# The last residual addition of a transformer layer made by accumulating transfers instead of the vector engine

## The chip, the cores and the metric

The kernel runs on one core of one Trainium2 chip. A core has a matrix engine (TensorE, PE in the profile), a vector engine (DVE), a scalar engine (ACT), a general-purpose engine (GpSimd, POOL) and a queue engine (SyncE, SP). Data moves between DRAM and the on-chip memory (SBUF) by transfers on 16 DMA engines that all queues share. A transfer that SP or ACT issues is a hardware transfer; one that POOL issues is a software transfer, whose descriptors POOL writes. The metric is the device time of one execution in microseconds (us), lower is better.

## The reference

One layer of an encoder for 576 tokens (512 of a prompt, 64 of a sample), 1024 channels wide:

```python
x = x + gt1[:, None] * rms_norm(m @ w_out, g_post_mix)
h = modulate(rms_norm(x, g_pre_ffn), sh2, sc2)
f = (jax.nn.silu(h @ w_gate) * (h @ w_up)) @ w_down
x = x + gt2[:, None] * rms_norm(f, g_post_ffn)
return x, (ka, va, ki, kb, vb)
```

The last line but one is what the change touches. `rms_norm` divides each token's row by the root of the mean of its squares. So the output is the residual x plus f, times gains per channel, times one inverse root per token.

## The kernel before, in words

All activations lie transposed: channels on the 128 partitions in KC = 8 blocks, tokens along the free dimension (T = 576, in two halves of HALF = 288). The residual is the tile `x1`, [128, 8, 576]; nothing writes it between the attention part and the last lines of the kernel, while the feed-forward part only reads it early on. Every engine runs its own program, written out by hand; semaphores order them.

The last stage is the down projection. The 8 output blocks d are made one after the other by PE (L2246, the last block in two halves of the tokens, L2222). For each block the weights come in two pieces k: SP loads a piece into `rawd` (L862), ACT makes its high part `dhi` (L1260), POOL the low part `dlo` (L1378). SP issues the load of a piece of block d when POOL has made the same piece of block d-1 (semaphore `d_lo`). ACT takes each finished block out of PSUM: squares for the norm, and `ymix` = f times gain (L1108, four tiles of two blocks each). POOL adds up the squares (L1348). PE sums them over the partitions (L2231), ACT takes the root (`rms`, L1138), DVE the inverse (`rstd`, L1893).

What follows is done for token half h = 0 and then for h = 1, by DVE, with a pair of blocks i = 0 to 3 in each instruction:

```python
for i in range(pairs + 1):
    if i < pairs:
        y2 = ymix[i][:, :, c0:c1]
        v.tensor_tensor(y2, y2, r2, ALU.mult).then_inc(yr3_ready, 1)
    if i:
        y2, x2 = ymix[i - 1][:, :, c0:c1], x1[:, 2 * i - 2:2 * i, c0:c1]
        v.wait_ge(yr3_ready, pairs * h + i)
        v.tensor_tensor(x2, y2, x2, ALU.add).then_inc(x2_ready, 1)
```

The product is L1901, the addition L1905, one behind the product of the next pair. After each addition SP issues two stores, one block each, of 128 rows of 288 numbers (1152 bytes) from `x1` to the output `yT` (L867), 16 in all. SP then waits for all of them (`y_out`) and the program ends at a common barrier (L247). POOL has issued one transfer in the whole kernel, `out_v_p` early on (L1331).

Of the kernel before, what the change touches and what calls it, by code (L numbers as in the profile page):

```python
# [24 lines left out]
ALU = mybir.AluOpType  # L25
# [5 lines left out]
KC = D // P  # L31
NS, NP_ = 64, 512
T = NS + NP_
HALF = T // 2
# [211 lines left out]
def build(nc, a, o):  # L246
    with ExitStack() as ctx:  # L247
# [6 lines left out]
        def sb(name, shape, dt=F32, where=None):  # L254
            n = int(np.prod(shape[1:])) * 4
            off = where
            if where is None:
                off = at["x"]
                at["x"] += -(-n // 32) * 32
            assert off + n <= nc.sbuf_usable_end, name  # L260
            return nc.alloc_sbuf_tensor_at(name, shape, dt, offset=off), off + n
# [111 lines left out]
        x1, _ = sb("x1", [P, KC, T], F32, A0)  # L373
# [80 lines left out]
        ymix = [sb(f"ymix{i}", [P, 2, T], F32, off_y[i])[0] for i in range(KC // 2)]  # L454
# [14 lines left out]
        def sem(name):  # L469
            return ctx.enter_context(nc.semaphore(name))  # L470
# [9 lines left out]
        k_out = [sem(f"k_out{i}") for i in range(len(KTILES))]  # L480
        vp_out, vs_out = sem("vp_out"), sem("vs_out")
        y_out = sem("y_out")
        g_out = [sem(f"g_out{i}") for i in range(2)]
        g_in = [sem(f"g_in{i}") for i in range(2)]
        gate_ready = sem("gate_ready")
# [27 lines left out]
        ysq_ready, acc_ready, acc_zero = sem("ysq_ready"), sem("acc_ready"), sem("acc_zero")  # L513
        yr_ready = sem("yr_ready")
        last_full, last_out = sem("last_full"), sem("last_out")
        stat3_full, rms3_ready, yr3_ready, x2_ready = (sem("stat3_full"), sem("rms3_ready"), sem("yr3_ready"),
                                                       sem("x2_ready"))
        gg_ready = sem("gg_ready")
        f_ready, f_hi, f_lo = sem("f_ready"), sem("f_hi"), sem("f_lo")
        y7_full, stat_full, rms_ready, shift_ready = sem("y7_full"), sem("stat_full"), sem("rms_ready"), sem("shift_ready")  # L520
# [46 lines left out]
        def taken(n, who):  # L567

            return takers[:n + 1].count(who)
# [10 lines left out]
        COLS = (slice(0, HALF), slice(HALF, T))  # L580
# [8 lines left out]
        def parts_of(c):  # L589

            return (own_hi[:, :], own_lo[:, :]) if c == C_GU + 1 else (whi[:, slot(c), :], wlo[:, slot(c), :])
# [9 lines left out]
        def wait_raw(eng, c):  # L601

            eng.wait_ge(raw_in[raw_slot(c)], 16 * (c // RAW + 1))

        def raw_of(c):
            return raw[:, raw_slot(c), :]
# [30 lines left out]
        def whole(i, k):  # L637

            return N_PROD * i + (HI_FIRST.index(k) if i == 0 else k) + 1

        def made(i, k):

            return N_PROD * i + k + 1
# [42 lines left out]
        def slot_free(eng, c):  # L686

            if c >= RING:
                wait_used(eng, c - RING)
# [63 lines left out]
        def _(sp):  # L753
# [56 lines left out]
            for c in range(RAW, C_OUT + 10):  # L810
# [6 lines left out]
                i = c - AT[("wo", 0)] - 2  # L817
# [36 lines left out]
            for d in range(KC):  # L854
                for k in range(2):
# [4 lines left out]
                    else:  # L860
                        sp.wait_ge(d_lo, 2 * (d - 2) + k + 1)
                    sp.dma_start(rawd[:, k, :], a["w_d"][2 * d + k]).then_inc(down_in[k], 16)  # L862
            for h in range(2):
                for i in range(KC // 2):
                    sp.wait_ge(x2_ready, KC // 2 * h + i + 1)
                    for kc in (2 * i, 2 * i + 1):
                        sp.dma_start(o["yT"][kc][:, h * HALF:(h + 1) * HALF], x1[:, kc, h * HALF:(h + 1) * HALF])\  # L867
                            .then_inc(y_out, 16)
            sp.wait_ge(y_out, 16 * 2 * KC)
            sp.wait_ge(vp_out, 16)  # L870
            sp.wait_ge(vs_out, 16)
            for s in k_out:
# [424 lines left out]
        @block.gpsimd  # L1297
        def _(pool):
            pool.memset(cf[:, :, :], 0.0).then_inc(consts, 1)
            pool.memset(ones[:, :], 1.0).then_inc(consts, 1)  # L1300
            pool.memset(eps[:, :], EPS).then_inc(consts, 1)

            def lo(c):

                wait_raw(pool, c)
                pool.wait_ge(w_hi, c + 1)
                if c == C_GU + 1:
                    pool.wait_ge(g_out[0], 16 * KC)
                else:
                    slot_free(pool, c)  # L1310
                whole, rest = parts_of(c)
                pool.tensor_tensor(rest, raw_of(c), whole.bitcast(F32), ALU.subtract).then_inc(w_lo, 1)  # L1312


            for c in range(3):
                lo(c)
            pool.wait_ge(trig_in, 32)
            for s in SCHED:
                if s[0] == "end":
                    c = s[1]  # L1320
                    if CH[c] not in ROPE_AT:
                        lo(c + RING)
                    else:
                        r = ROPE_AT[CH[c]]
                        if r >= N_VEC:
                            turns_of(pool, c, r)
                        lo(c + RING)
                elif s[0] == "v" and s[1] == 1:

                    pool.wait_ge(pj_act, taken(tile_of[("v", 1)], "A"))  # L1330
                    pool.dma_start(o["v_p"], vt[:, 3:7, 0:VW]).then_inc(vp_out, 16)  # L1331
            for d in range(KC):
                pool.wait_ge(m_hi, d + 1)
                if d == KC // 2:
                    pool.wait_ge(g_out[1], 16 * KC)
                pool.tensor_tensor(ml[:, d, :], mt[:, :], mh[:, d, :].bitcast(F32), ALU.subtract).then_inc(m_lo, 1)
                lo(AT[("wo", d)] + RING)
            pool.memset(acc1[:, :], 0.0).then_inc(acc_zero, 1)
            pool.wait_ge(m_lo, KC)
            pool.memset(hf1[0][:, :, HALF:HX], 0.0).then_inc(pads, 1)  # L1340
            pool.wait_ge(acc_zero, 1)

            def squares(n, d, acc, sq):

                pool.wait_ge(ysq_ready, n * (KC + 2) + d + 1)
                if d:
                    pool.wait_ge(acc_ready, (N_SUM0 if n else KC - 1) + d)
                pool.tensor_tensor(acc[:, :], acc[:, :], sq, ALU.add).then_inc(acc_ready, 1)  # L1348

            def y_tile(d):  # L1350

                if d < KC - 2:
                    squares(0, d, acc1, sq1[:, d, :])

            for d in range(KC):
                if d < KC - 1:
                    lo(C_OUT + d + RING)
                y_tile(d)
            lo(C_OUT + KC - 1 + RING)

            lo(C_GU + N_STD - 1)
            for i in range(N_PAIR):
                if i:
                    pool.wait_ge(st_full, made(i - 1, 5))
                for k in POOL_LO:
                    src = operand(pool, i, k)
                    pool.wait_ge(st_hi, whole(i, k))
                    operand_free(pool, i, k)
                    pool.tensor_tensor(op_lo[k][:, :], src, op_hi[k][:, :].bitcast(F32), ALU.subtract).then_inc(st_lo, 1)  # L1369
                if i == 0:  # L1370
                    pool.memset(acc2[:, :], 0.0).then_inc(acc_zero, 1)
                    pool.wait_ge(acc_zero, 2)

            def lo_down(d, k):
                pool.wait_ge(down_in[k], 16 * (d + 1))
                pool.wait_ge(d_hi, 2 * d + k + 1)
                wait_down(pool, d - 1, k)
                pool.tensor_tensor(dlo[k][:, :], rawd[:, k, :], dhi[k][:, :].bitcast(F32), ALU.subtract)\  # L1378
                    .then_inc(d_lo, 1)

            for d in range(KC - 1):
                lo_down(d + 1, 0)
                lo_down(d + 1, 1)
                squares(1, d, acc2, sq2[d % 3][:, :])


        @block.vector
        def _(v):
# [133 lines left out]
            for s in SCHED:  # L1522
# [16 lines left out]
                elif s[0] == "osplit":  # L1539
                    for i in range(s[1], s[2]):  # L1540
                        kc = OT_ORDER[i]
                        v.wait_ge(ot_hi, i + 1)
                        v.tensor_tensor(otl[:, kc, :], oT[:, kc, :], oth[:, kc, :].bitcast(F32), ALU.subtract).then_inc(ot_lo, 1)
                elif s[0] == "v":
                    t = s[1]
                    v.wait_ge(pj_act, taken(tile_of[("v", t)], "A"))
                    link(v.tensor_scalar(wis[:, t, :], vt[:, 2 if t == 0 else 2 + t, VW:VWI], IDX_SCALE, None, ALU.mult))
                elif s[0] == "idx":
                    t, h = s[1], s[2]
# [10 lines left out]
                elif s[0] == "idxmask":  # L1560
                    t = s[1]
# [3 lines left out]
                elif s[0] == "topk":  # L1565
                    t, r = s[1], s[2]
# [6 lines left out]
                elif s[0] == "qk":  # L1573
                    u = s[1]
                    g, t, diff = unit(u)
# [15 lines left out]
                elif s[0] == "comb":  # L1591
                    u = s[1]
                    g, t, diff = unit(u)
# [17 lines left out]
                elif s[0] == "pv":  # L1611
                    u = s[1]
                    g, t, diff = unit(u)
# [276 lines left out]
            for h in range(2):  # L1890
                c0, c1 = h * HALF, (h + 1) * HALF
                v.wait_ge(rms3_ready, h + 1)
                v.reciprocal(rstd3[:, c0:c1], rms3[:, c0:c1]).then_inc(rstd_ready, 1)  # L1893
                v.wait_ge(rstd_ready, 6 + h)
                v.wait_ge(last_out, h + 1)
                r2 = rstd3[:, c0:c1].unsqueeze(1).to_broadcast([P, 2, HALF])
                pairs = KC // 2
                for i in range(pairs + 1):
                    if i < pairs:
                        y2 = ymix[i][:, :, c0:c1]  # L1900
                        v.tensor_tensor(y2, y2, r2, ALU.mult).then_inc(yr3_ready, 1)  # L1901
                    if i:
                        y2, x2 = ymix[i - 1][:, :, c0:c1], x1[:, 2 * i - 2:2 * i, c0:c1]
                        v.wait_ge(yr3_ready, pairs * h + i)
                        v.tensor_tensor(x2, y2, x2, ALU.add).then_inc(x2_ready, 1)  # L1905


        @block.tensor
# [467 lines left out]
```

## Time and profile before

| | before |
|---|---|
| median of 3 runs | 977.62 us (977.47 to 978.65) |
| the profiled execution's own time | 977.59 us |
| its span, first to last instruction | 975.8 us |
| PE busy | 926.4 us, 95% of the span |
| DVE busy | 582.8 us, 60% |
| ACT busy | 464.3 us, 48% |
| POOL busy | 340.0 us, 35% |

The profiled execution lies 0.03 us below the median of the runs, so its rows can stand for them; 1.8 us of its time lie outside the span. The busy shares are means over the whole layer: PE is busy nearly throughout, but not in the last 12 us, and those are the ones that the change touches.

### The profile page before, as it was taken

Reading aid. Unit: us, or ns where it says so; the run is one execution under the profiler, and the core shown is the slowest. Engines: PE = TensorE matmul, PEld = TensorE weight load, DVE = VectorE, ACT = ScalarE, POOL = GpSimd, SP = SyncE. Lnnn points to the kernel's source line nnn. Section 1 sums busy time; section 2 is a strip of 40 time slices with the busy share of each in tenths; the row PEclk is TensorE's granted clock in tenths of the full one; section 3 lists DMA queues with packets and bytes.
Section 4 is the critical chain, followed back from the end, with each engine's and each line's share of the span. In section 5 each row is a group of like instructions: output and inputs, shape, how many; then the busy total and the mean of one; then the engine's idle time right before and its main releaser. Section 6 shows DMA issues by size and latency. Waiting matters only on the chain. (4 is left out here: it accounts for less than half of the span.)

```text
span 975.8 us, 17662 instructions
## 1 busy us (share of the span) xinstructions
PE 926.4 (95%) x6864; PEld 878.5 (90%) x6864; DVE 582.8 (60%) x1101; ACT 464.3 (48%) x895; POOL 340.0 (35%) x193
## 2 busy tenths in 40 slices
PE   4889999999999999999999899999999999999995
PEld 1688898899998999988888789999999999999995
DVE  4767559897975333153200589999999999200006
ACT  4665334556467554353343584454444547322121
POOL 2031005555363322134444242333333331544450
PEclk9899999999999999999999999999999999999998
DMA  9841013231321013167865401232222322122202
GB/s 363 312 129 49 8 66 98 102 107 69 117 90 68 23 56 139 51 227 267 329 210 185 156 1 44 95 123 87 87 87 88 105 100 90 62 88 89 90 30 97
DMA packets 35619, 111.84 MB, mean 115 GB/s; under 512 B 4240, under 2 KB 9360, under 8 KB 35280
## 3 DMA queue, kind: packets, MB, share of 16 engines
q1 hardware_dynamic: 31152, 102.48, 30.2%
q10 hardware_dynamic: 4112, 6.93, 1.9%
q8 instruction: 55, 0.90, 0.4%
q0 software_dynamic: 272, 1.31, 0.3%
q14 instruction: 28, 0.23, 0.1%
HBM read 100.38 MB, written 10.32 MB: 113 GB/s over the span
## 5 line engine op out<-in xcount | busy, mean ns | idle before, releaser
L1312 POOL TENSOR_TENSOR wlo<-raw,whi 128x1024 fp32r<-128x1024 f32 x53 | 133.0, 2511 | 233.0 <-ACT whi L883 223.7
L1955 PE MATMUL pj<-hh,whi 128*128 128x288 f32 x544 | 124.9, 311 | 5.4 <-ACT zs L964 2.4
L1955 PE MATMUL pj<-hh,wlo 128*128 128x288 f32 x544 | 117.3, 297 | 0.0
L1955 PE MATMUL pj<-hl,whi 128*128 128x288 f32 x544 | 117.2, 297 | 0.0
L1369 POOL TENSOR_TENSOR op_lo<-ssum,op_hi 128x512 fp32r<-128x512 f32 x40 | 53.7, 1365 | 148.6 <-PE pj L2209 131.9
L1955 PEld LDWEIGHTS pj<-hh,whi 128*128 128x128 f32 x544 | 87.4, 192 | 8.2 <-issue 3.8
L1955 PEld LDWEIGHTS pj<-hh,wlo 128*128 128x128 f32 x544 | 88.3, 190 | 0.0
L1955 PEld LDWEIGHTS pj<-hl,whi 128*128 128x128 f32 x544 | 88.2, 190 | 0.0
L1200 ACT ACTIVATE op_hi<-ssum 128x512 fp32r<-128x512 f32 x80 | 50.3, 628 | 72.4 <-DVE ssum L1703 54.4
L1893 DVE RECIPROCAL rstd<-rms 128x288 f32<-128x288 f32 x2 | 3.9, 1954 | 122.3 <-ACT rms L1138 122.3
L1378 POOL TENSOR_TENSOR dlo<-rawd,dhi 128x1408 fp32r<-128x1408 f32 x14 | 46.7, 3333 | 84.4 <-ACT dhi L1260 84.4
L2246 PE MATMUL pj<-fh,dhi 128*128 128x288 f32 x308 | 66.1, 296 | 2.3 <-DVE up L1846 1.9
L2246 PE MATMUL pj<-fh,dlo 128*128 128x288 f32 x308 | 66.1, 296 | 0.0
L2246 PE MATMUL pj<-fl,dhi 128*128 128x288 f32 x308 | 65.8, 295 | 0.0
L1260 ACT ACTIVATE dhi<-rawd 128x1408 fp32r<-128x1408 f32 x16 | 22.1, 1378 | 85.2 <-PE pj L2246 85.2
L883 ACT ACTIVATE whi<-raw 128x1024 fp32r<-128x1024 f32 x53 | 55.7, 1053 | 6.5 <-ACT gz L988 5.0
L1074 ACT ACTIVATE pt<-tb 128x384 f32<-128x384 f32 (+3 forms) x60 | 26.8, 447 | 61.6 <-PE tb L2077 61.4
L2246 PEld LDWEIGHTS pj<-fh,dhi 128*128 128x128 f32 x308 | 49.5, 188 | 2.8 <-DVE up L1846 2.2
L2246 PEld LDWEIGHTS pj<-fl,dhi 128*128 128x128 f32 x308 | 49.5, 188 | 0.0
L2246 PEld LDWEIGHTS pj<-fh,dlo 128*128 128x128 f32 x308 | 49.4, 188 | 0.0
L1200 ACT ACTIVATE op_hi<-sraw 128x512 fp32r<-128x512 f32 x60 | 37.4, 624 | 11.1 <-PE pj L2209 11.1
L2093 PE MATMUL pvb<-vt,pt 128*128 128x128 f32 x312 | 41.2, 274 | 0.0
(290 smaller groups left out, 2752.6 us busy)
## 6 DMA issues: line engine op xcount, KB each, us to landing
raw<-in_w_s SPq DMA_DIRECT2D x54, 512.0 KB, 4.4
sraw<-in_w_s SPq DMA_DIRECT2D x40, 512.0 KB, 4.2
rawa<-in_w_ada SPq DMA_DIRECT2D x32, 512.0 KB, 6.2
rawd<-in_w_d SPq DMA_DIRECT2D x16, 704.0 KB, 4.0
raw<-in_w_ada SPq DMA_DIRECT2D x16, 512.0 KB, 10.3
g_raw<-gz ACTq DMA_DIRECT2D x16, 288.0 KB, 2.2
gate<-g_raw SPq DMA_DIRECT2D x8, 576.0 KB, 3.8
rawv<-in_w_v SPq DMA_DIRECT2D x8, 324.0 KB, 5.0
```

The source lines that it names most:

```text
L883: act.activation(parts_of(c)[0], raw_of(c), ACT.Copy).then_inc(w_hi, 1)
L1074: act.activation(pt[:, sets % 3, 0:NBLK[t] * P], tb[:, 0:NBLK[t] * P], ACT.Copy)\
L1200: act.activation(op_hi[k][:, :], src, ACT.Copy).then_inc(st_hi, 1)
L1260: act.activation(dhi[k][:, :], rawd[:, k, :], ACT.Copy).then_inc(d_hi, 1)
L1312: pool.tensor_tensor(rest, raw_of(c), whole.bitcast(F32), ALU.subtract).then_inc(w_lo, 1)
L1369: pool.tensor_tensor(op_lo[k][:, :], src, op_hi[k][:, :].bitcast(F32), ALU.subtract).then_inc(st_lo, 1)
L1378: pool.tensor_tensor(dlo[k][:, :], rawd[:, k, :], dhi[k][:, :].bitcast(F32), ALU.subtract)\
L1893: v.reciprocal(rstd3[:, c0:c1], rms3[:, c0:c1]).then_inc(rstd_ready, 1)
L1955: ins = mm(pj[tile % 2][:, h, 0:HALF], w[:, slot(c), b:b + P], x[:, kc, h * HALF:(h + 1) * HALF], start=(kc == first and w is whi and x is ...
L2093: ins = mm(pvb[:, at_:at_ + P], pt[:, n % 3, b * P:(b + 1) * P], vt[:, VBLK[t] + b, col:col + P], start=(b == 0), stop=(b == NBLK[t] - 1))
L2246: ins = mm(pj[tile % 2][:, h, 0:HALF], w[k][:, b * P:(b + 1) * P], x[kc][:, h * HALF:(h + 1) * HALF], start=(kc == 0 and w is dhi and x is ...
```

## The change

SP stores the residual `x1` to the output in the middle of the down projection, eight stores of one block each (576 tokens), behind the weight loads of d = 2. DVE only makes the products. POOL then issues eight accumulating transfers (four pairs of blocks for each half of the tokens), which add the product in SBUF to the residual in DRAM; `accum_op` makes the transfer read the destination, add and write. POOL's first one waits until the residual has landed (`y_base`), and each waits for its product (`yr3_ready`). The stores of SP at the end are gone.

```diff
-            for h in range(2):
-                for i in range(KC // 2):
-                    sp.wait_ge(x2_ready, KC // 2 * h + i + 1)
-                    for kc in (2 * i, 2 * i + 1):
-                        sp.dma_start(o["yT"][kc][:, h * HALF:(h + 1) * HALF], x1[:, kc, h * HALF:(h + 1) * HALF])\
-                            .then_inc(y_out, 16)
-            sp.wait_ge(y_out, 16 * 2 * KC)
+                if d == 2:
+                    for kc in range(KC):
+                        sp.dma_start(o["yT"][kc], x1[:, kc, :]).then_inc(y_base, 16)
+            sp.wait_ge(y_out, 16 * 2 * (KC // 2))
...
+            pool.wait_ge(y_base, 16 * KC)
+            for h in range(2):
+                for i in range(KC // 2):
+                    pool.wait_ge(yr3_ready, KC // 2 * h + i + 1)
+                    pool.dma_start(o["yT"][2 * i:2 * i + 2, :, COLS[h]].rearrange("k p t -> p k t"), ymix[i][:, :, COLS[h]],
+                                   accum_op=ALU.add).then_inc(y_out, 16)
...
-                pairs = KC // 2
-                for i in range(pairs + 1):
-                    if i < pairs:
-                        y2 = ymix[i][:, :, c0:c1]
-                        v.tensor_tensor(y2, y2, r2, ALU.mult).then_inc(yr3_ready, 1)
-                    if i:
-                        y2, x2 = ymix[i - 1][:, :, c0:c1], x1[:, 2 * i - 2:2 * i, c0:c1]
-                        v.wait_ge(yr3_ready, pairs * h + i)
-                        v.tensor_tensor(x2, y2, x2, ALU.add).then_inc(x2_ready, 1)
+                for i in range(KC // 2):
+                    y2 = ymix[i][:, :, c0:c1]
+                    v.tensor_tensor(y2, y2, r2, ALU.mult).then_inc(yr3_ready, 1)
```

On DVE, at the end of its program, first token half, before (a number behind a tile's name is that of its buffer: ymix_245 to ymix_248 are the four pairs, x_126 is `x1`):

```order
L1893 RECIPROCAL rstd_141<-rms_140 128x288 [waits rms3_ready,pj_act]
L1901 TENSOR_TENSOR ymix_245<-ymix_245,rstd_141 128x2x288 [waits last_out,rstd_ready]
L1901 TENSOR_TENSOR ymix_246<-ymix_246,rstd_141 128x2x288
L1905 TENSOR_TENSOR x_126<-ymix_245,x_126 128x2x288 [waits yr3_ready]
L1901 TENSOR_TENSOR ymix_247<-ymix_247,rstd_141 128x2x288
L1905 TENSOR_TENSOR x_126<-ymix_246,x_126 128x2x288 [waits yr3_ready]
L1901 TENSOR_TENSOR ymix_248<-ymix_248,rstd_141 128x2x288
L1905 TENSOR_TENSOR x_126<-ymix_247,x_126 128x2x288 [waits yr3_ready]
L1905 TENSOR_TENSOR x_126<-ymix_248,x_126 128x2x288 [waits yr3_ready]
```

The same place in the changed kernel:

```order
L1896 RECIPROCAL rstd_141<-rms_140 128x288 [waits rms3_ready,pj_act]
L1902 TENSOR_TENSOR ymix_245<-ymix_245,rstd_141 128x2x288 [waits last_out,rstd_ready]
L1902 TENSOR_TENSOR ymix_246<-ymix_246,rstd_141 128x2x288
L1902 TENSOR_TENSOR ymix_247<-ymix_247,rstd_141 128x2x288
L1902 TENSOR_TENSOR ymix_248<-ymix_248,rstd_141 128x2x288
```

The four additions are gone, and the four products stand one behind the other; the second half repeats this.

On POOL, whose program ended with the sum of squares of block 6, the changed kernel's end is this (the first half's four transfers; four like them follow for the second half):

```order
L1375 TENSOR_TENSOR dlo_242<-rawd,dhi_241 128x1408 [waits down_used,d_hi,down_in0]
L1375 TENSOR_TENSOR dlo_244<-rawd,dhi_243 128x1408 [waits pj_full,d_hi,down_in1]
L1345 TENSOR_TENSOR acc_137<-acc_137,sq_0_249 128x576 [waits acc_ready,ysq_ready]
L1386 DMA out_yT<-ymix_245 128x2x288 [waits yr3_ready,y_base]
L1386 DMA out_yT<-ymix_246 128x2x288 [waits yr3_ready]
L1386 DMA out_yT<-ymix_247 128x2x288 [waits yr3_ready]
L1386 DMA out_yT<-ymix_248 128x2x288 [waits yr3_ready]
```

Nothing of POOL's earlier work moves; the transfers come behind all of it.

On SP, the end of the program in the changed kernel, from the loads of d = 1 on:

```order
L862 DMA rawd<-in_w_d 128x1408 [waits d_lo_vec] x2
L862 DMA rawd<-in_w_d 128x1408 [waits d_lo] x2
L865 DMA out_yT<-x_126 128x576 x8
L862 DMA rawd<-in_w_d 128x1408 [waits d_lo] x10
L247 UNCONDITIONAL_BRANCH [waits k_out2,k_out1,k_out3,k_out0,k_out4,vs_out,k_out5,vp_out,y_out]
```

The eight stores of the residual now stand between the second load of d = 2 and the first of d = 3, and the 16 stores that stood behind the last load are gone.

## Rows read from the trace of the kernel before

**Rows 1.** The chain that ended last, in order of time: start, us, what.

```profile
838.91 105.44 PE pj L2246 x792
...
956.79 6.77 PE pj L2222 x51
963.57 0.49 PE pj L2231 x2
964.05 0.01 issue
964.07 0.77 PE pj L2231 x2
964.83 0.02 issue
964.86 0.51 ACT rms L1138
965.37 0.02 issue
965.39 1.97 DVE rstd L1893
967.36 0.02 issue
967.38 1.43 DVE ymix L1901 x2
968.81 0.67 DVE x L1905
...
972.15 0.67 DVEq L247
```

**Rows 2.** Timeline of DVE, last 20 us: start, us, instructions, idle time before.

```profile
957.43 1.95 DVE L1893 RECIPROCAL rstd<-rms 128x288 f32<-128x288 f32 x1 [121.75 <-ACT rms L1138]
959.42 1.43 DVE L1901 TENSOR_TENSOR ymix<-ymix,rstd 128x576 f32<-128x576 f32 x2
...
963.44 1.42 DVE L1905 TENSOR_TENSOR x<-ymix,x 128x576 f32<-128x576 f32 x2
965.39 1.95 DVE L1893 RECIPROCAL rstd<-rms 128x288 f32<-128x288 f32 x1 [0.53 <-ACT rms L1138]
...
971.40 1.42 DVE L1905 TENSOR_TENSOR x<-ymix,x 128x576 f32<-128x576 f32 x2
```

**Rows 3.** The output's transfers: the line of their issue, and from issue to landing.

```profile
L867 SPq DMA_DIRECT2D out_yT<-x x16: 332/432/456, 961.5 to 973.5; - x16
...
DMA to landing us min/median/max: 1.7/1.9/1.9
```

**Rows 4.** The program's end, line 247: duration ns, start us.

```profile
L247 SPq COMPARE_BRANCH  x1: 38/38/38, 975.4 to 975.4; - x1
...
L247 PEldq EVENT_SEMAPHORE  x1: 51/51/51, 975.8 to 975.8; - x1
```

**Rows 5.** Stretches: length, busy us (PE, PEld, DVE, ACT, POOL), clock, DMA share, GB/s.

```profile
532.00:538.00 6.00, 6.00 (x61) 4.92 (x64) 0.00 (x0) 3.49 (x6) 2.11 (x1) 1.00 1.07 354
...
973.50:974.00 0.50, 0.00 (x0) 0.00 (x0) 0.00 (x0) 0.00 (x0) 0.00 (x0) 0.50 0.85 297
974.50:975.00 0.50, 0.00 (x0) 0.00 (x0) 0.00 (x0) 0.00 (x0) 0.00 (x0) 0.50 0.82 293
```

**Rows 6.** The one software transfer: POOL's duration in ns, start; landing.

```profile
L1331 POOL DMA_DIRECT2D out_v_p<-vt x1: 832/832/832, 131.7 to 131.7; - x1
...
DMA to landing us min/median/max: 5.2/5.2/5.2
```

**Rows 7.** DMA from 130 to 140 us in 40 slices: GB/s, then the queue.

```profile
GB/s 0 0 0 66 0 0 0 0 0 0 0 0 307 369 430 430 410 348 410 430 410 369 369 410 492 62 0 0 0 0 0 0 0 0 0 0 0 0 0 0
...
q0 software_dynamic: 272, 1.31, 32.8%
```

**Rows 8.** POOL's timeline, 838 to 856 us, and its last instruction.

```profile
840.12 3.24 POOL L1378 TENSOR_TENSOR dlo<-rawd,dhi 128x1408 fp32r<-128x1408 f32 x1 [1.36 <-ACT dhi L1260]
...
849.53 3.22 POOL L1378 TENSOR_TENSOR dlo<-rawd,dhi 128x1408 fp32r<-128x1408 f32 x1 [4.79 <-ACT dhi L1260]
...
949.12 1.42 POOL L1348 TENSOR_TENSOR acc<-acc,sq 128x576 f32<-128x576 f32 x1
```

**Rows 9.** ACT's timeline in the same stage, the weight pieces of d = 2 and 3.

```profile
856.79 1.38 ACT L1260 ACTIVATE dhi<-rawd 128x1408 fp32r<-128x1408 f32 x1 [7.39 <-PE pj L2246]
...
865.55 1.38 ACT L1260 ACTIVATE dhi<-rawd 128x1408 fp32r<-128x1408 f32 x1 [5.90 <-PE pj L2246]
```

**Rows 10.** Transfer issues by line: count, KB each, median us to landing.

```profile
rawd<-in_w_d SPq DMA_DIRECT2D x16, 704.0 KB, 4.0
...
ro<-in_cache_k SPq DMA_DIRECT2D x6, 128.0 KB, 2.0
```

More of the change, by code:

```diff
@@ L482, in build @@
         y_out = sem("y_out")
+        y_base = sem("y_base")
         g_out = [sem(f"g_out{i}") for i in range(2)]
@@ L515, in build @@
         last_full, last_out = sem("last_full"), sem("last_out")
-        stat3_full, rms3_ready, yr3_ready, x2_ready = (sem("stat3_full"), sem("rms3_ready"), sem("yr3_ready"),
-                                                       sem("x2_ready"))
+        stat3_full, rms3_ready, yr3_ready = sem("stat3_full"), sem("rms3_ready"), sem("yr3_ready")
         gg_ready = sem("gg_ready")
```

## The prediction

> **What bounds the kernel now.** I read the chain of waits first, from its end. Through the down projection the chain is PE and nothing else (one stretch of 105.44 us), and PE's last matmul is followed by a tail in which one engine works at a time: the sum over partitions, the root, the inverse, four products and four additions on DVE [rows 1]. The timeline of DVE gives the sizes: the last two additions start at 971.40 and take 1.42, so DVE ends at 972.82, and a product or an addition costs 0.67 to 0.68 when it follows another [rows 1, 2]. SP's last store is issued at 973.5 and lands 1.9 later, at 975.4; there SP's wait ends, and the barrier takes the last 0.4 to 975.8 [rows 3, 4]. So only what happens between 967.38 (first product of the second half) and 975.4 can be won or lost at the end, 8.0 us, 0.8% of the time. The profiled execution took 977.59 with a span of 975.8, so 1.8 lie outside the span; the median of the runs is 977.62, and I add differences of the span to it.
>
> **What goes.** In the second half four additions leave DVE. The four products now run back to back from 967.38 and end at 967.38 + 0.75 = 968.13, 968.8, 969.5 and 970.15, against 972.82 for the last addition: 2.7 us earlier. The stores behind them go as well, with their path from DVE's end to landing, 975.4 - 972.82 = 2.6.
>
> **What comes, at the end.** Four accumulating transfers per half, each of 256 rows of 1152 bytes, 295 KB, issued by POOL. POOL is free: its last instruction ends at 950.5 [rows 8]. No accumulating transfer is in the trace, so I bound it from both sides.
>
> POOL's own share: the one software transfer took POOL 0.83 us, with 272 packets of which 16 close it, so 256 of data, the same count as here [rows 6, 7]. From its issue at 131.7 to the first slice with its data (the 13th of 0.25 us from 130, so 133.0) it takes 1.3; the data end at about 136.3, and landing at 131.7 + 5.2 = 136.9 is 0.6 later.
>
> The data's share: at the very end the stores of 1152-byte rows kept the DMA engines 0.84 busy at 295 GB/s [rows 5], which is 351 GB/s when full, and 295 KB take 0.84 us. The load of the residual, rows of the same length from DRAM, ran at 354 GB/s over six full microseconds [rows 5]: 0.83. An accumulating transfer does both, it reads DRAM and SBUF and writes DRAM.
>
> Low end: adding costs nothing, 0.84 each. Then POOL paces them, 0.83 apiece: issues at 968.2, 969.0, 969.9, 970.7; the last one's data start at 972.0 and end at 972.8, landing 973.4, span 973.8. That is 2.0 less than before: 975.6.
>
> Middle: the two readings follow each other on the DMA engines, 0.84 + 0.84 = 1.68 each. The first data come at 968.2 + 1.3 = 969.5, four transfers take 6.7, to 976.2, landing 976.8, span 977.2: 1.4 more than before, **979.0**. A slower POOL hides behind this: even at 1.66 per transfer (twice as many descriptors to write) the last issue is at 968.2 + 5.0 = 973.2, its data end at 973.2 + 1.3 + 1.68 = 976.2, the same.
>
> High end: no overlap at all, each transfer pays a landing of a small load, 2.0 [rows 10], and one of a small store, 1.9 [rows 3], 3.9 each. Then the first half doesn't finish before the second begins. It starts at 959.42 + 0.75 + 1.3 = 961.5, so the eight end at 961.5 + 8 x 3.9 = 992.7, span 993.7: 17.9 more, 995.5.
>
> I take the middle. Stores and loads of such rows overlap in this trace (stores of 1.9 us from issue to landing follow each other at the rate of full engines), which speaks against the high end; for the low end a second reading would have to be free, while one reading alone already fills the engines at 354 GB/s.
>
> The Trainium skill has a measurement that bears on this, on the page "Collectives: The Full Stack", section "The bandwidth ceiling: the fold count and why AG ≠ RS ≠ AR": a transfer that adds reads two sources through one ring and ran at 1 / 1.93 of a copy's rate. By it the estimate is 0.84 x 1.93 = 1.62 each and 978.8 in place of 979.0. No row here shows it.
>
> **What comes, in the middle.** Eight stores of 295 KB, 2.36 MB, follow the second load of d = 2 in SP's queue, at 843.4, when POOL has made the low part that this load waits for (840.12 + 3.24) [rows 8]. That load lands 4.0 later [rows 10]; the stores take 2.36 MB / 351 GB/s = 6.7, so the engines are taken until about 843.4 + 4.0 + 6.7 = 854.1. The next load, of d = 3, is issued at 849.53 + 3.22 = 852.75 [rows 8] and would land at 854.1 + 4.0 = 858.1 at the latest. ACT takes that piece at 865.55, and what it waits for there is PE [rows 9]. So 7 us of cover remain and the cost is nothing; without the cover the delay would be at most 858.1 - 856.75 = 1.4 us, once. POOL's wait on `y_base` ends around 855, a hundred us before it needs it.
>
> The first half's four products end 2.7 us earlier as well. DVE waits for PE and ACT before the second half begins (0.53 of idle time before the reciprocal was left even with the additions: they ended at 963.44 + 1.42 = 964.86, the reciprocal starts at 965.39 [rows 2]), so nothing of that moves the second half.
>
> **The rivals.** First, **adding is free** and POOL paces the transfers: the low end, 975.6. For it: engines that are not full would have room. Against it: they are full with one stream. It decides where a transfer costs under about 1.0 us; faster by more than 0.2% it is only just, since 0.2% (1.96 us, about what a measurement of this kernel can tell from no change) lies at 975.66. Chance 0.2, of which half beyond the bound.
>
> Second, **the first half blocks the second**. The second half's data can start at 969.5, the first half's at 961.5; when a transfer costs more than 8.0 / 4 = 2.0 us, on the DMA engines or on POOL, all eight run in one row and the span ends at 962.5 + 8 x. At 2.5 us this is 982.5, 6.7 more: 984.3. At 3.4, four times a store, 989.7 and 991.5. For it: a transfer that must read its destination before it writes may not stream as a store does, and the only software transfer in the trace was a plain store, so that neither POOL's nor the engines' part of an adding one has a row. Against it: nothing in the trace is that slow per row. Chance 0.27.
>
> Third, **the base stores hold up the weights**, where the engines serve stores slower than the rows say: from 7 us of extra delay on, PE waits, and each further us is one of the time; 12 us of delay would give 982 in all with the middle's tail. Chance 0.03.
>
> The forecast of 1.68 per transfer, from 1.2 to 1.95 us, gives 977.1 to 980.1; chance 0.5. Slower by over 0.2% needs 979.6 in time, that is a transfer of 1.83 us or more; I give that part of it 0.17 and the rest 0.33.
>
> **The numbers.** Predicted 979.0. Faster 0.10 (half of the first rival), same 0.33 + 0.10 = 0.43, slower 0.17 + 0.27 + 0.03 = 0.47. The range from 975.6 (low end) to 984.5 (second rival at 2.5 us) leaves out the slower part of the second rival, about 0.12, and a little below the low end, 0.05.
>
> **What would show it.** In the profile after, DVE's last product should end at about 970.2, in both halves products should stand in one row, and PE's last stretch should not move. The software queue should hold eight transfers more, with POOL at 0.8 to 1.7 us each. The step that carries all is the time from the first product of the second half to the last landing: about 8.7 us by the middle, 5.3 by the low end, over 11 by the second rival. There a first half whose data still flow at 969.5 shows the second rival; a last transfer that lands 2.7 to 3.0 after its issue shows the first. I am wrong if POOL needs over 2 us for one transfer, if the last landing comes over 4 us after the last data, or if ACT's piece at 865.55 waits for a load instead of PE.

## The result, and the profile after

| | before | after |
|---|---|---|
| median | 977.79 us of 6 runs (977.38 to 979.25) | 982.03 us of 6 runs (981.20 to 984.16) |
| ratio | | 1.0042 [1.0031, 1.0053] |
| span of the profiled execution | 975.8 us | 981.8 us |
| second inverse's start to the span's end | 10.4 us | 14.1 us |

The changed kernel is slower by 4.2 us. The profiled execution of after took 983.62 us, 1.6 above its median, and its tail also starts late: the inverse of the second half starts at 967.70, against 965.39 before [rows 2]. That part is not the change's. An operation of DVE near 800 us, ahead of everything that was changed, already starts 1.46 late (first line before, second after):

```profile
799.73 0.68 DVE L1790 TENSOR_TENSOR op_lo<-ssum,op_hi 128x512 fp32r<-128x512 f32 x1
801.19 0.68 DVE L1793 TENSOR_TENSOR op_lo<-ssum,op_hi 128x512 fp32r<-128x512 f32 x1
```

From there to the inverse it is 165.66 before and 166.51 after; the last experiment, which has no stores in the middle, has 166.52 too, and the whole rows, which have the change up to there, 165.62. So the executions are compared from that inverse on: 975.8 - 965.39 = 10.4 before, 981.8 - 967.70 = 14.1 after, 3.7 us more, which agrees with the times.

The chain that ended last, after, in order of time (start, us, what):

```profile
967.17 0.51 ACT rms L1135
967.68 0.02 issue
967.70 1.96 DVE rstd L1896
969.66 0.02 issue
969.69 0.77 DVE ymix L1902
970.46 0.29 issue
970.75 3.68 POOL out_yT L1386 x3
974.42 1.24 POOLq L247
```

In the place of seven more steps of DVE [rows 1] stands POOL. The timelines of DVE and POOL in the changed kernel show how they follow each other:

```profile
961.73 2.77 DVE L1902 TENSOR_TENSOR ymix<-ymix,rstd 128x576 f32<-128x576 f32 x4
967.70 1.95 DVE L1896 RECIPROCAL rstd<-rms 128x288 f32<-128x288 f32 x1 [3.20 <-ACT rms L1135]
969.69 2.77 DVE L1902 TENSOR_TENSOR ymix<-ymix,rstd 128x576 f32<-128x576 f32 x4
963.06 4.91 POOL L1386 DMA_DIRECT2D out_yT<-ymix  x4 [10.23 <-DVE ymix L1902]
970.75 4.91 POOL L1386 DMA_DIRECT2D out_yT<-ymix  x4 [2.77 <-DVE ymix L1902]
```

DVE does win what was expected: its four products take 2.77 and it ends at 972.46, 4.8 after the inverse's start, against 7.4 before. POOL needs 4.91 for four transfers, 1.2 each. The DMA view from 958 to 986 us, in 40 slices of 0.7, shows where the rest goes (GB/s, then the software queue's packets, MB and share of the 16 engines):

```profile
GB/s 23 0 0 0 0 0 0 0 0 25 105 151 193 95 178 155 142 173 161 199 115 125 146 173 120 156 176 160 176 191 179 69 7 0 0 0 0 0 0 0
q0 software_dynamic: 2176, 2.36, 62.2%
```

Data flow from about 965 to 980 without a gap, at 95 to 199 GB/s, where the stores before ran at 351 when the engines were full [rows 5]. That is some 15.5 us for eight transfers, 2.0 each. POOL has written its last descriptors at 975.7; SP waits until the last transfer has landed (line 247, duration in ns, start):

```profile
L247 SPq COMPARE_BRANCH  x1: 38/38/38, 981.2 to 981.2; - x1
L247 PEldq EVENT_SEMAPHORE  x1: 51/51/51, 981.8 to 981.8; - x1
```

The issues of the eight transfers show the same by their landing, 4.5 to 8.4 us against 1.7 to 1.9 of the stores [rows 3]:

```profile
L1386 POOL DMA_DIRECT2D out_yT<-ymix x8: 1202/1948/2721, 963.1 to 972.9; - x8
DMA to landing us min/median/max: 4.5/6.9/8.4
```

### The profile page after: what moved, and what is told of

It is laid out like the page before. It is cut to its first block and busy times, and to the rows that moved or that the text cites. A ratio compares the mean times of both kernels' runs of the same rounds, so it can differ in the third digit from the quotient of the medians.

```text
span 981.8 us, 17655 instructions
## 1 busy us (share of the span) xinstructions
PE 925.5 (94%) x6864; PEld 878.2 (89%) x6864; DVE 577.5 (59%) x1093; ACT 463.8 (47%) x895; POOL 349.8 (36%) x201
```

## The experiments

**Plain software stores.** One line of the changed kernel:

```diff
-                    pool.dma_start(..., ymix[i][:, :, COLS[h]],
-                                   accum_op=ALU.add).then_inc(y_out, 16)
+                    pool.dma_start(..., ymix[i][:, :, COLS[h]]).then_inc(y_out, 16)
```

> The eight transfers of POOL stay, but store instead of adding, so that the output holds only the product and the residual is left out. Theory A (the adding keeps the DMA engines busy about 2.0 us per transfer where a store takes 0.84): the data are no longer the bound, POOL paces the transfers, the end comes 5 us or more before the changed kernel's, at about 976.2 in time (975 to 977.5). Theory B (the software path, 1.2 us of POOL per transfer and 1.7 to the first data, is what costs): within 1 us of the changed kernel, 981 to 983. Theory C (the stores of the residual in the middle, or something else ahead of the tail, cost the 4 us): also 981 to 983, but with the tail shorter than in the changed kernel and PE's last matmul 2 us later than before.

Measured: 976.19 us, 0.9989 [0.9980, 0.9998] of before. The tail is 976.2 - 967.19 = 9.0 us. Its DMA view, same window and columns, and its timelines:

```profile
GB/s 23 0 0 0 0 0 0 0 211 244 309 342 336 244 0 0 0 0 0 283 257 303 349 388 105 0 0 0 0 0 0 0 0 0 0 0 0 0 0 0
q0 software_dynamic: 640, 2.36, 23.7%
967.19 1.95 DVE L1895 RECIPROCAL rstd<-rms 128x288 f32<-128x288 f32 x1 [3.21 <-ACT rms L1135]
970.24 2.89 POOL L1386 DMA_DIRECT2D out_yT<-ymix  x4 [4.77 <-DVE ymix L1901]
```

The same bytes over the same queue, issued by the same engine, in 24% of the engines' time instead of 62%, with a gap between the halves. So theories B and C fall: with plain stores in its place, and the additions left out, the tail is 1.4 us shorter than before, and it is the adding that loses 5.1. What comes with `accum_op` is more than one thing: the rows are also no longer put together (2176 packets against 640), and this run doesn't part the two. The share of the queue times the 28 us of the window is the engine time, the sum of the packets' times over 16 engines: a plain store takes 0.237 x 28 / 8 = 0.83 us per transfer, an adding one 0.622 x 28 / 8 = 2.18. This is a little more than the 2.0 us that pass, since adding packets overlap on an engine (from 976 to 979 us their share is 1.19). POOL too is shorter without it, 0.72 each instead of 1.2.

**Only the second half adds.** The first half goes back to DVE and SP, and SP stores only the second half of the residual in the middle (the lines of POOL and DVE, cut):

```diff
-            for h in range(2):
-                for i in range(KC // 2):
-                    pool.wait_ge(yr3_ready, KC // 2 * h + i + 1)
+            for i in range(KC // 2):
+                pool.wait_ge(yr3_ready, KC // 2 * 1 + i + 1)
...
+                    if i and h == 0:
+                        y2, x2 = ymix[i - 1][:, :, c0:c1], x1[:, 2 * i - 2:2 * i, c0:c1]
...
```

> The first half of the tokens is added by DVE and stored by SP as before, the second half by four accumulating transfers. Theory A (four transfers of 2.0 us behind the last products are the tail): the end moves little against the changed kernel, 0 to 1 us earlier, 981.0 to 982.0, since the second half's data start at about 2.4 us after its first product either way. Rival D (all eight in one row: the first half's transfers hold the engines when the second half starts): the second half starts 2 us or more sooner and the time falls to 980 or less.

Measured: 982.44 us (979.77 to 983.24), ratio 1.0042 [1.0029, 1.0056], with a tail of 981.1 - 967.13 = 14.0 us: the same as with all eight. Its rows:

```profile
967.13 1.95 DVE L1902 RECIPROCAL rstd<-rms 128x288 f32<-128x288 f32 x1 [0.53 <-ACT rms L1142]
969.12 2.76 DVE L1910 TENSOR_TENSOR ymix<-ymix,rstd 128x576 f32<-128x576 f32 x4
970.45 4.91 POOL L1392 DMA_DIRECT2D out_yT<-ymix  x4 [18.19 <-DVE ymix L1910]
GB/s 0 0 0 0 0 0 0 0 72 306 150 303 147 295 303 110 0 0 0 0 53 94 184 143 140 176 166 186 189 189 143 21 0 0 0 0 0 0 0 0
```

The four transfers find idle engines (GB/s are 0 until 972) and still take until 980. The end comes where theory A put it, and rival D, that the first half holds up the second, falls: four transfers alone make the tail. Their data take from 972 to about 979.8, 7.8 us.

**Only the first half adds**, the mirror image (the condition on DVE reads `h == 1`, POOL waits for products 1 to 4, SP stores the first half of the residual in the middle):

> The first half of the tokens by four accumulating transfers, the second half by DVE and SP as before. Theory A: the first half's data are through about 8 us after they start, as the second half's first store is issued, so the tail is that of the kernel before, 977.3 to 978.5 in time. Rival D: they hold the engines longer and the last stores land 2 us or more late, 979.5 or more. Theory C (the stores of the residual in the middle cost): 979.5 or more with PE's last matmul late.

Measured: 978.12 us, ratio 1.0001 [0.9990, 1.0011], tail 975.5 - 965.12 = 10.4, from this inverse on:

```profile
965.12 1.95 DVE L1902 RECIPROCAL rstd<-rms 128x288 f32<-128x288 f32 x1 [3.20 <-ACT rms L1142]
```

As theory A says: with the adding out of the last half, nothing is left of the loss, and nothing is gained either.

**The residual stored twice.** The kernel before, with the stores of the middle added:

```diff
+                if d == 2:
+                    for kc in range(KC):
+                        sp.dma_start(o["yT"][kc], x1[:, kc, :]).then_inc(y_base, 16)
+            sp.wait_ge(y_base, 16 * KC)
...
+                        if h == 0 and i == 1:
+                            v.wait_ge(y_base, 16 * KC)
```

> The kernel before with the residual's eight stores added behind the second weight load of d = 2, and everything else as it was (the output is stored over them at the end). Theory A: covered, within 0.5 us of the kernel before, 977.3 to 978.3. Theory C: 980 or more, with PE's last matmul 2 us later in the profile.

Measured: 978.69 us (976.79 to 980.65), ratio 1.0004 [0.9995, 1.0012], tail 975.7 - 965.24 = 10.5. The median is 0.4 above the range that I gave, but the interval of the ratio contains 1, and PE, whose last matmuls set the inverse at 965.24 (965.39 before), is not late:

```profile
965.24 1.95 DVE L1898 RECIPROCAL rstd<-rms 128x288 f32<-128x288 f32 x1 [0.53 <-ACT rms L1143]
```

The stores in the middle cost nothing that can be measured.

**Whole rows at the end.** Four transfers of 2304-byte rows instead of eight of 1152:

```diff
-            for h in range(2):
-                for i in range(KC // 2):
-                    pool.wait_ge(yr3_ready, KC // 2 * h + i + 1)
-                    pool.dma_start(o["yT"][2 * i:2 * i + 2, :, COLS[h]]..., ymix[i][:, :, COLS[h]],
+            for i in range(KC // 2):
+                pool.wait_ge(yr3_ready, KC // 2 + i + 1)
+                pool.dma_start(o["yT"][2 * i:2 * i + 2]..., ymix[i][:, :, :],
```

> Only the size of a transfer changes: the adding waits for the second half's products and is made by four transfers of whole rows (2304 bytes, 590 KB each) instead of eight of 1152 bytes; same bytes in all. Theory A1 (bytes: two readings at a full engine's rate, and nothing overlaps): a transfer takes 3.4 to 4.0 us, the four 14 to 16, and from the second inverse's start to the span's end it is 19 to 22 us against 14.1 in the changed kernel. Theory A2 (each row pays a fixed wait for the reading of its destination, whatever its length): 2.0 us per transfer, 8 in all, the same 14.1 us.

**Half rows.** Only 144 of 288 tokens in each transfer:

```diff
+                    cols = slice(h * HALF, h * HALF + HALF // 2)
-                    pool.dma_start(o["yT"][2 * i:2 * i + 2, :, COLS[h]]..., ymix[i][:, :, COLS[h]],
+                    pool.dma_start(o["yT"][2 * i:2 * i + 2, :, cols]..., ymix[i][:, :, cols],
```

> Each of the eight transfers adds only the first 144 of its 288 tokens (rows of 576 bytes, as many rows); the other half of the additions is left out, so the output holds the bare residual there. Theory A1 (bytes): a transfer takes about 1.0 us, POOL's 1.2 us paces them, and from the second inverse's start to the span's end it is 10.5 to 11.5 us against 14.1. Theory A2 (a fixed wait per row): still 2.0 per transfer and 14 us.

Measured, one run each: 985.94 us with a tail of 984.1 - 965.51 = 18.6 for the whole rows, 980.22 with 978.4 - 966.99 = 11.4 for the half rows. The inverse and the software queue from 958 to 986 us, whole rows first; for the half rows also POOL's last four transfers and the GB/s in slices of 0.7 us from 958:

```profile
965.51 1.95 DVE L1895 RECIPROCAL rstd<-rms 128x288 f32<-128x288 f32 x1 [3.21 <-ACT rms L1135]
q0 software_dynamic: 1088, 2.36, 48.7%
```

```profile
966.99 1.95 DVE L1897 RECIPROCAL rstd<-rms 128x288 f32<-128x288 f32 x1 [3.21 <-ACT rms L1135]
970.04 4.91 POOL L1387 DMA_DIRECT2D out_yT<-ymix  x4 [2.77 <-DVE ymix L1903]
GB/s 0 0 0 0 0 0 0 0 12 87 125 88 123 96 119 134 58 0 0 15 97 114 115 100 99 116 127 59 0 0 0 0 0 0 0 0 0 0 0 0
q0 software_dynamic: 2176, 1.18, 44.3%
```

In engine time that is 0.487 x 28 / 4 = 3.41 us per transfer of whole rows, 2.18 for 1152 bytes, 0.443 x 28 / 8 = 1.55 for half rows, all of 256 rows. The steps, 1.23 for 295 KB more and 0.63 for 147 KB more, lie on one line: about 1.25 us per 295 KB and 0.92 us that do not depend on the length, 58 ns for each of an engine's 16 rows (an estimate from three lengths, the shortest and the longest with one run each). So neither theory is right alone. A2 fails clearly on both tails (it said 14). A1 has the tail of the half rows (10.5 to 11.5), but by luck: it put a transfer at 1.0 us with POOL's 1.2 as the pace, while the four of the second half need some 5.5 us for their data (about 971.8 to 977.3), 1.4 each, so that the engines are the pace. For the whole rows it has the transfer (3.41, at the low end of 3.4 to 4.0) and a tail 0.4 too long (19 to 22).

**One pair by a transfer.** The kernel before, with one accumulating transfer in the second half; SP stores the residual of that pair in the middle and leaves out its two stores at the end (the lines of POOL and DVE, cut):

```diff
+            pool.wait_ge(y_base, 32)
+            pool.wait_ge(yr3_ready, KC // 2 + 1)
+            pool.dma_start(o["yT"][0:2, :, COLS[1]]..., ymix[0][:, :, COLS[1]],
+                           accum_op=ALU.add).then_inc(y_acc, 16)
...
-                    if i:
+                    if i > h:
```

> The kernel before, with only the first pair of the second half added by one accumulating transfer, which starts while DVE still works. Theory A (2.0 us on the engines, beside the stores): DVE ends 0.67 earlier, and the last store lands 0.2 to 0.7 earlier, since the transfer's 2.0 us and six stores of 0.42 fit between its start and the last store; 977.3 to 978.2, which timing alone can't tell from the kernel before; in the profile 9.7 to 10.3 us from the second inverse's start to the span's end, against 10.4. Rival (a software transfer at the very end costs 4 us by its own path, however many there are): 12 us or more.

Measured: 977.69 us, 1.0005 [0.9996, 1.0015]; no difference, but the tail is 976.6 - 965.81 = 10.8, longer than before where I expected it shorter. Its issues:

```profile
971.14 1.42 DVE L1911 TENSOR_TENSOR x<-ymix,x 128x576 f32<-128x576 f32 x2
L869 SPq DMA_DIRECT2D out_yT<-x x14: 332/432/478, 962.0 to 973.3; - x14
L1389 POOL DMA_DIRECT2D out_yT<-ymix x1: 1216/1216/1216, 969.1 to 969.1; - x1
L247 SPq COMPARE_BRANCH  x1: 38/38/38, 976.2 to 976.2; - x1
```

DVE ends 6.7 after the inverse's start instead of 7.4, so the addition was won. But SP's last store is issued at 973.3 and its wait ends 2.9 later, where the stores of before landed in 1.9 [rows 3]. The DMA engines' busy share from 970 to 977 us, in tenths and 40 slices, shows why (this run with its software queue, then before):

```profile
DMA  0000099866999999999999999999997400000000
q0 software_dynamic: 272, 0.29, 35.5%
DMA  0089599103985980069689699499100000000000
```

The one adding transfer takes 0.355 x 7 = 2.5 us of all engines, and from 971 to about 975 they have no idle stretch, where before they had several. The rival of 12 us or more falls too.

**POOL adds two pairs.** No accumulating transfer at all:

```diff
+            for i in range(2):
+                x2 = x1[:, 2 * i:2 * i + 2, COLS[1]]
+                pool.wait_ge(yr3_ready, KC // 2 + i + 1)
+                pool.tensor_tensor(x2, ymix[i][:, :, COLS[1]], x2, ALU.add).then_inc(xp_ready, 1)
...
-                    if i:
+                    if i > 2 * h:
...
```

> No accumulating transfer: in the second half POOL adds the first two pairs in SBUF while DVE makes the products and adds the last two, stores by SP as before. If POOL and DVE work side by side, DVE ends 1.3 us earlier and POOL's two additions of 1.43 end with it: 9.0 to 9.4 us from the second inverse's start to the span's end against 10.4, 976.4 to 977.2 in time. If they hold each other up at the SBUF, 10.4 or more and no gain.

Measured: 979.49 us, 1.0024 [1.0015, 1.0033], tail 978.5 - 966.02 = 12.5. The timelines of DVE and POOL:

```profile
968.01 5.17 DVE L1907 TENSOR_TENSOR ymix<-ymix,rstd 128x576 f32<-128x576 f32 x4
973.10 1.42 DVE L1911 TENSOR_TENSOR x<-ymix,x 128x576 f32<-128x576 f32 x2
968.84 3.71 POOL L1390 TENSOR_TENSOR x<-ymix,x 128x576 f32<-128x576 f32 x2 [17.70 <-DVE ymix L1907]
```

DVE's four products take 5.17 instead of 2.77, and POOL's two additions 3.71 where one of this size takes 1.42 [rows 8], so 2.84 for two: they hold each other up. The Trainium skill, page "SBUF — State Buffer", section "Who interferes with whom", says that a DVE instruction with two SBUF inputs contends with a POOL instruction that reads SBUF; the rows agree. No version here beats the kernel before with its output whole.

## Why the prediction was right, and where it was off

The time lies in the range, and the likeliest of the three outcomes, slower by more than 0.2% (0.47), came true; but 979.0, the one number predicted, is 3.0 below the measured 982.03, and the forecast's own band for a transfer of 1.2 to 1.95 us (977.1 to 980.1) was missed. That the range reaches 982.03 at all is the work of the second rival at 2.5 us a transfer, which is not what happened: so far it was luck. In the tail the miss is 2.3: 14.1 measured, 977.2 - 965.39 = 11.8 forecast; where the rest of the 3.0 lies no trace shows.

- **What goes** was right: the products end at 4.8 after the inverse's start (970.15 - 965.39 = 4.8 was forecast), and the second half of DVE does not start sooner: its idle time before the inverse grows from 0.53 [rows 2] to 3.20.
- **What comes in the middle** was right: the residual stored twice shows it, at 1.0004. In the changed kernel the load of d = 3 is issued at 855.08, ACT takes it at 867.85, and what it waits for is still PE:

```profile
855.08 0.34 SPq L862 DMA_DIRECT2D rawd<-in_w_d  x1
867.85 1.38 ACT L1257 ACTIVATE dhi<-rawd 128x1408 fp32r<-128x1408 f32 x1 [5.91 <-PE pj L2243]
```

- **What comes at the end** named the right place: an adding transfer keeps the DMA engines busy longer than a store, and this is the bound. Its sizes were too small. The kernel in which only the second half adds lets it be read piece by piece. From the end of the first product (969.12 + 0.75 = 969.87) to POOL's start it is 0.58, forecast 0.07; from there to the first slice with data (the 21st of 0.7, from 972.0) 1.6, forecast 1.3; the data until about 979.8, 7.8 us for four transfers, 2.0 each, forecast 1.68 each and 6.7 in all; to the end of SP's wait 0.9, forecast 0.6; the barrier 0.4 as forecast. Together 2.2 more, and half of it is the data. So the step that failed is "0.84 + 0.84 = 1.68 each". It counted two readings of bytes; the runs show 2.0 us in passing, and in engine time 2.18, of which 1.25 grow with the bytes and 0.92 don't. That the growing part is two readings one behind the other is not shown: it is less than 1.68. The other pieces are small terms that were taken from a plain transfer's row; POOL's own 1.2 instead of 0.83 stays hidden behind the engines, as the prediction said.
- The load in that sum was read unlike the store. The store's rate was divided by the engines' share, 295 / 0.84, the load's 354 GB/s was not divided by its 1.07 [rows 5]; done alike, the load is 0.89 us and the sum 1.73, which does not close the gap.
- **The first rival**, adding is free, is what the plain stores show (976.19, against 975.6 worked out; in the tail 1.4 us gained of the 2.0 forecast): the price of everything but the adding was right within 0.6 us.
- **The second rival** got close to the time of its onset, 2.0 us per transfer, but not as a mechanism: at 2.0 the halves just follow each other without a gap, and without the first half the tail is as long. Its price grows only beyond that. Its sign, a first half whose data still flow when the second's could begin, nearly came and would have misled: half of the bytes are through only at about 972.7, and POOL issues the second half's first transfer at 970.75. It took the run without the first half to decide.
- **The third rival** did not happen.
- One slip: the 8.7 and 5.3 us at the end of the prediction are counted from the end of the first product, not from its start as it says there. So counted it is 981.2 - 970.44 = 10.8 in the changed kernel, between the middle and the second rival.

The rule of the Trainium skill on the second reading ("Collectives: The Full Stack", section "The bandwidth ceiling: the fold count and why AG ≠ RS ≠ AR"), measured there on a ReduceScatter against an AllGather, gave 1.62 per transfer as an estimate. Here, with rows of 1152 bytes, adding took 2.18 / 0.83 = 2.6 times a store's engine time, not 1.93; the direction agrees, the factor doesn't for rows this short. For the whole rows it is nearer, 3.41 / (2 x 0.83) = 2.05, if a plain store of twice the bytes takes twice the time, which no run tested.

## What to carry to other kernels

An addition moved from an engine into an accumulating transfer is not free work. Here it cost 2.0 us of all DMA engines for each 295 KB where a store took 0.84, and in a tail where nothing else runs none of this is hidden: 7.8 of the 14.0 us where only the second half adds; four additions of 0.67 us were cheaper. Where such a transfer has work behind it to hide in, as the first half had, it cost nothing that could be measured (1.0001), but then the addition it replaces was hidden as well. Before moving work off the engine at the end of the chain, compare the two in the place where the chain ends, and test with the operation left out of the transfer: that one line told the adding from the path to the transfer's start.

## What the runs showed that was not expected

- An adding transfer's engine time has a part that does not depend on the row's length: 1.55, 2.18 and 3.41 us for 256 rows of 576, 1152 and 2304 bytes. What it is, whether the wait for the reading or the descriptors, no run here tells apart.
- The plain software stores were put together into fewer packets (640, with 2.36 MB), the adding ones not (2176 for the same bytes). That more packets alone are the price is unlikely but not excluded: the hardware stores before also had one packet for each row of 1152 bytes and ran at 351 GB/s when the engines were full [rows 5], yet no software store with a packet for each row was run.
- The first software transfer after a long pause began 0.58 to 0.60 us after what it waited for, the first of the second half 0.31 when four had gone before. Left open.
